# RWKV-7 hybrid decoder layer on eight cores: one ring over all eight PSUM banks in place of three rings

**Profile.** The page is one execution under the profiler, slowest core; times in us unless marked ns, Lnnn a source line. Parts: engine busy times, 40 slices in busy tenths (PEclk is TensorE's granted clock), DMA queues, the critical chain, the costliest instruction groups (busy, mean ns, idle before and its releaser), DMA issues.

```text
span 2875.4 us, 85670 instructions; the slowest of 8 cores (2853.9 to 2875.4 us)
## 1 busy us (share of the span) xinstructions
PE 2106.9 (73%) x35760; PEld 1301.7 (45%) x35760; DVE 1707.3 (59%) x2826; ACT 1670.1 (58%) x3312; POOL 688.9 (24%) x1152
## 2 busy tenths in 40 slices
PE   2677777777777777766677766746788477888897
PEld 1355555555555555645454544523344233333443
DVE  2666466655765576556666566642445275767684
ACT  3677677776776777766666666535544252535241
POOL 0332123221322123222212112102344520212121
PEclk9778787888878888877777777757999699999999
DMA  5100011000100000000000000141334870111101
GB/s 155 31 32 3 32 32 32 17 18 32 32 17 17 32 32 10 18 17 17 17 17 2 17 17 2 54 109 54 75 86 81 145 130 23 52 45 48 46 25 44
DMA packets 56922, 119.54 MB, mean 42 GB/s; under 512 B 6816, under 2 KB 30368, under 8 KB 56544
## 3 DMA queue, kind: packets, MB, share of 16 engines
q1 hardware_dynamic: 26016, 94.15, 9.7%
q0 software_dynamic: 30528, 19.90, 5.5%
HBM read 116.62 MB, written 17.30 MB: 47 GB/s over the span
## 4 chain that ended last, share of the span: by engine, by line
PE 41%; DVE 22%; ACT 21%; issue 11%; DMA 3%; POOL 1%; POOLq 1%; SPq 0%; DVEq 0%; ACTq 0%
PE pb L531 12%; PE pcq L564 7%; PE pcq L1680 4%; PE pb L542 2%; DVE NL L956 2%; ACT xsq L745 2%; PE pb L1225 2%; PE pb L1680 2%; PE pb L1294 2%; ACT NL L818 2%; PE pbf L514 1%; DVE hd L1777 1%; DVE cB L1777 1%; PE pbf L582 1%; POOL wu L1194 1%
## 5 line engine op out<-in xcount | busy, mean ns | idle before, releaser
L531 PE MATMUL pb<-uT,w_in_bf 128*128 128x256 bf16 (+2 forms) x1872 | 357.4, 351 | 47.5 <-ACT lwbuf L756 33.2
L531 PEld LDWEIGHTS pb<-uT,w_in_bf 128*128 128x128 bf16 x1872 | 187.5, 107 | 199.7 <-issue 105.7
L765 ACT ACTIVATE tmp<-pb,pc 128x256 f32<-128x256 f32 (+2 forms) x234 | 132.1, 568 | 247.6 <-PE pb L531 246.5
L967 DVE TENSOR_TENSOR TT<-pcq,TT 128x512 bf16<-128x512 f32 x325 | 209.3, 683 | 96.8 <-PE pcq L564 96.0
L564 PE MATMUL pcq<-NL 64*64 64x64 bf16 x9360 | 224.4, 207 | 44.1 <-DVE S L995 21.8
L564 PEld LDWEIGHTS pcq<-NL 64*64 64x64 bf16 x9360 | 200.2, 122 | 106.8 <-issue 100.5
L1062 POOL COPY carry<-tmp 128x1 f32<-128x1 f32 x234 | 43.5, 186 | 842.9 <-ACT tmp L765 842.2
L1672 PE MATMUL pcq<-u2T,wu 128*128 128x512 bf16 x936 | 220.0, 388 | 15.9 <-DVE hal L1775 12.3
L564 PE MATMUL pcq<-TT,NL 64*64 64x64 bf16 x5200 | 153.0, 208 | 84.1 <-ACT NL L818 43.8
L818 ACT ACTIVATE NL<-pcq 128x512 bf16<-128x512 f32 x325 | 190.3, 598 | 7.3 <-PE pcq L564 5.9
L564 PEld LDWEIGHTS pcq<-TT,NL 64*64 64x64 bf16 x5200 | 129.9, 123 | 119.5 <-issue 107.2
(11 more groups left out here) (253 smaller groups left out, 5246.4 us busy)
## 6 DMA issues: line engine op xcount, KB each, us to landing
xb<-xl SPq DMA_DIRECT2D x65, 512.0 KB, 4.3
hb<-hmid SPq DMA_DIRECT2D x33, 512.0 KB, 3.7
wu<-w_up POOLq DMA_DIRECT2D x176, 64.0 KB, 3.5
xbc<-xl SPq DMA_DIRECT2D x18, 512.0 KB, 7.8
hmid<-xrc SPq DMA_DIRECT2D x17, 512.0 KB, 3.5
out<-hb SPq DMA_DIRECT2D x16, 512.0 KB, 2.6
w_dn_bf<-w_down POOLq DMA_DIRECT2D x22, 256.0 KB, 21.0
kbuf<-w_in SPq DMA_DIRECT2D x4, 896.0 KB, 5.6
```

The costliest lines, as they stand in the source:

```text
L531: ins = e.matmul(b[:, 0:W], w_in[:, dk, cc * 128:(cc + 1) * 128], uT[:, dk, 0:W], start=(dk == 0), stop=(dk == 7))
L765: ins = e.activation(out=tmp[z % 2][:, 1:W + 1], in_=ringP["pj", t, cc][:, 0:W], func=AF.Copy, scale=pc[:, MU + cc:MU + cc + 1])
L967: ins = e.tensor_tensor(out=TT[x][n][:, :, :], in0=two(ringC["T", ch, lev]), in1=TT[x][o][:, :, :], op=ALU.add)
```

**Starting point.**

- median of 3 runs: 2876.07 us (2875.47 to 2876.13)
- profiled execution, its own time: 2876.98 us
- its span on the slowest core (core 7): 2875.4 us
- spans of the eight cores: 2853.9 to 2875.4 us
- TensorE busy, matmuls: 2106.9 us, 73% of the span
- VectorE busy: 1707.3 us, 59%
- ScalarE busy: 1670.1 us, 58%
- GpSimd busy: 688.9 us, 24%
- mean granted TensorE clock, core 7: 0.826 of full speed

**Computes.**

```python
def rwkv7_step(S, inp):
    r, w, k, v, a, b = inp
    sa = jnp.einsum('bhij,bhj->bhi', S, a)
    S = S * w[:, :, None, :] + sa[..., None] * b[:, :, None, :] + v[..., None] * k[:, :, None, :]
    y = jnp.einsum('bhij,bhj->bhi', S, r)
    return S, y
```

**Modification.** The three rings of the RWKV pass become one ring over all eight banks, `ringR`. Single takes go round the eight banks in TensorE's program order; a double take starts at an even bank (and skips one if the count is odd). The banks are declared as one tensor `pall`; the old names are views of it, so that the attention and FFN passes keep ringP, ringT and ringB on the same banks as before. bf16 transposes use a bank through a bitcast. Every other line of the diff changes only the ring that a take or a reader names.

```diff
-    pbank = [es.enter_context(nc.psum_tensor("pb%d" % i, [128, 512], F32)) for i in range(2)]
-    pcq = es.enter_context(nc.psum_tensor("pcq", [128, 4, 512], F32))
-    pbank += [pcq[:, i, :] for i in range(4)]
-    pbh = [es.enter_context(nc.psum_tensor("pbf%d" % i, [128, 1024], BF16)) for i in range(2)]
+    pall = es.enter_context(nc.psum_tensor("pall", [128, 8, 512], F32))
+    pcq = pall[:, 2:6, :]
+    pbank = [pall[:, i, :] for i in range(6)]
+    pbh = [pall[:, i, :].bitcast(BF16) for i in (6, 7)]
...
-    rings = (ringP, ringC, ringT, ringB)
+    ringR = Ring([pall[:, i, :] for i in range(8)], [pall[:, i:i + 2, :] for i in (0, 2, 4, 6)])
+    rings = (ringP, ringC, ringT, ringB, ringR)
...
-                    b = ringT.take(q, ("x", t, c), (u_Tv if c % 2 else u_Ta, (t, c)))
+                    b = ringR.take(q, ("x", t, c), (u_Tv if c % 2 else u_Ta, (t, c))).bitcast(BF16)
...
-                b = ringP.take(q, ("lw", t, hp), (s_lw, (t, hp)))
+                b = ringR.take(q, ("lw", t, hp), (s_lw, (t, hp)))
...
-                b = ringP.take(q, ("pj", t, cc), (pj, (t, cc)))
+                b = ringR.take(q, ("pj", t, cc), (pj, (t, cc)))
...
-            b = ringC.take(q, key, (freed, fkey))
+            b = ringR.take(q, key, (freed, fkey))
...
-                        b = ringT.take(q, ("tk", ch, z), (tk, (ch, 2 * z + 1)))
+                        b = ringR.take(q, ("tk", ch, z), (tk, (ch, 2 * z + 1))).bitcast(BF16)
...
-                b = ringC.take2(q, ("A", ch), (e_A, ch))
+                b = ringR.take2(q, ("A", ch), (e_A, ch))
```

More of the change, by code:

```diff
@@ L535, in prep @@
                 q.wait_ge(*lo_g[t])
-                b = ringP.take(q, ("gq", t, hp), (s_gq, (t, hp)))
+                b = ringR.take(q, ("gq", t, hp), (s_gq, (t, hp)))
                 p_gq.done(e.matmul(b[:, 0:W], gup[:, hp * 128:(hp + 1) * 128], sg_bf[:, 0:W], start=True, stop=True), (t, hp))
@@ L540, in prep @@
                 q.wait_ge(*k_sq[t, hp])
-                b = ringP.take(q, ("ss", t, hp), (k_ln, (t, hp)))
+                b = ringR.take(q, ("ss", t, hp), (k_ln, (t, hp)))
                 p_ks.done(e.matmul(b[:, 0:W], bones[:, :], rn[hp % 2][:, 0:W], start=True, stop=True), (t, hp))
@@ L545, in prep @@
                 q.wait_ge(*d_rk[t, hp])
-                b = ringP.take(q, ("bon", t, hp), (d_bon, (t, hp)))
+                b = ringR.take(q, ("bon", t, hp), (d_bon, (t, hp)))
                 p_bon.done(e.matmul(b[:, 0:W], bones[:, :], rkk[hp % 2][:, 0:W], start=True, stop=True), (t, hp))
@@ L673, in state @@
                 q.wait_ge(*e_S[u - 1])
-            b = ringC.take(q, ("S", u), (e_S, u))
+            b = ringR.take(q, ("S", u), (e_S, u))
             for h in range(8):
@@ L764, in prep @@
                     q.wait_ge(*pj_cy[PROJ_SEQ[z - 2]])
-                ins = e.activation(out=tmp[z % 2][:, 1:W + 1], in_=ringP["pj", t, cc][:, 0:W], func=AF.Copy, scale=pc[:, MU + cc:MU + cc + 1])
+                ins = e.activation(out=tmp[z % 2][:, 1:W + 1], in_=ringR["pj", t, cc][:, 0:W], func=AF.Copy, scale=pc[:, MU + cc:MU + cc + 1])
                 pj_tmp.done(ins._wait_ge(*p_pj[t, cc]), (t, cc))
@@ L776, in prep @@
                     q.wait_ge(*y_o[SBS[t - 2][0] + SBS[t - 2][1] - 1])
-                ins = e.activation(out=gq[p][:, hp, 0:W], in_=ringP["gq", t, hp][:, 0:W], func=AF.Copy)
+                ins = e.activation(out=gq[p][:, hp, 0:W], in_=ringR["gq", t, hp][:, 0:W], func=AF.Copy)
                 s_gq.done(ins._wait_ge(*p_gq[t, hp]), (t, hp))
@@ L790, in prep @@
                 c_ = gaps(clb[hp % 2], n)
-                ins = e.activation(out=r, in_=ringP["ss", t, hp][:, 0:W], func=AF.Ln, scale=2.0 ** 30, bias=kc[:, TINY:TINY + 1])
+                ins = e.activation(out=r, in_=ringR["ss", t, hp][:, 0:W], func=AF.Ln, scale=2.0 ** 30, bias=kc[:, TINY:TINY + 1])
                 k_ln.done(ins._wait_ge(*p_ks[t, hp]), (t, hp))
@@ L817, in delta @@
                     n = 1 - lev % 2
-                    ins = e.activation(out=L_[x][n], in_=two(ringC["L2", ch, lev]), func=AF.Copy)
+                    ins = e.activation(out=L_[x][n], in_=two(ringR["L2", ch, lev]), func=AF.Copy)
                     l_L.done(ins._wait_ge(*p_L2[ch, lev]), (ch, lev))
@@ L851, in norm_out @@
             else:
-                ins = e.activation(out=ysq, in_=two(ringC["var", ch]), func=AF.Ln, scale=1.0 / 64, bias=kc[:, GNE:GNE + 1])
+                ins = e.activation(out=ysq, in_=two(ringR["var", ch]), func=AF.Ln, scale=1.0 / 64, bias=kc[:, GNE:GNE + 1])
                 y_ln.done(ins._wait_ge(*p_var[ch]), ch)
@@ L908, in prep @@
                 q.wait_ge(*pj_c0[t, cc])
-                ins = e.scalar_tensor_tensor(out=dst, in0=ringP["pj", t, cc][:, 0:W], scalar=pc2[:, OMU + cc:OMU + cc + 1],
+                ins = e.scalar_tensor_tensor(out=dst, in0=ringR["pj", t, cc][:, 0:W], scalar=pc2[:, OMU + cc:OMU + cc + 1],
                                              in1=tmp[z % 2][:, 0:W], op0=ALU.mult, op1=ALU.add)
@@ L946, in prep @@
                 hp = {14: 0, 16: 1, 18: 2, 19: 3}[i]
-                ins = e.tensor_tensor(out=bon[p][:, hp, 0:W], in0=ringP["bon", t, hp][:, 0:W], in1=Vf[:, hp, 0:W], op=ALU.mult)
+                ins = e.tensor_tensor(out=bon[p][:, hp, 0:W], in0=ringR["bon", t, hp][:, 0:W], in1=Vf[:, hp, 0:W], op=ALU.mult)
                 d_bon.done(ins._wait_ge(*p_bon[t, hp]), (t, hp))
@@ L966, in delta @@
                     o, n = lev % 2, 1 - lev % 2
-                    ins = e.tensor_tensor(out=TT[x][n][:, :, :], in0=two(ringC["T", ch, lev]), in1=TT[x][o][:, :, :], op=ALU.add)
+                    ins = e.tensor_tensor(out=TT[x][n][:, :, :], in0=two(ringR["T", ch, lev]), in1=TT[x][o][:, :, :], op=ALU.add)
                     l_T.done(ins._wait_ge(*p_T[ch, lev]), (ch, lev))
@@ L998, in state @@
                 q.wait_ge(*e_ya[ch])
-                e_y.done(e.tensor_tensor(out=yt, in0=two(ringC["yb", ch]), in1=yt, op=ALU.add)._wait_ge(*p_yb[ch]), ch)
+                e_y.done(e.tensor_tensor(out=yt, in0=two(ringR["yb", ch]), in1=yt, op=ALU.add)._wait_ge(*p_yb[ch]), ch)
         def norm_out(ch, x, part):
@@ L1007, in norm_out @@
                     q.wait_ge(*y_o[ch - 1])
[L1008 removed]
+                y_c.done(e.scalar_tensor_tensor(out=yc, in0=two(ringR["mu", ch]), scalar=-1.0 / 64, in1=yt, op0=ALU.mult, op1=ALU.add)._wait_ge(*p_mu[ch]), ch)
             else:
```

57 lines of the change are left out of this document (28 added, 29 removed).

**Predicted.** No engine was full; TensorE mostly waited for PSUM copies whose results it didn't need. Gains of 77 + 70 + 9 + 3 + 1 = 160 us, plus 11 for the clock, made 171: 2876.98 - 171 = 2706 us, range 2640 to 2800.

**After the run.** Change in run time: -7.2%.

The changed kernel takes 2668.11 us (median of 4 runs), the kernel before 2876.1 beside it: ratio 0.928, 95% interval 0.926 to 0.931, or 208 us less. Forecast: 2706, range 2640 to 2800. The profiled run took 2666.74 us; its slowest core is core 3. Lines after 377 are one higher than before (in the kernels of the experiments by up to eleven more).

What follows compares the result with a forecast made beforehand.

Steps and rivals of the forecast that it cites:

- Passed waits, 0: TensorE in the RWKV pass: waits already passed are not issued again, 2622 to 2471; 0 to 30 us possible, 0 taken.
- A's middle: Middle of a typical four-chunk stretch, bound by TensorE: 5.2 us of bank waits go, 0.9 given back, 4.5 us gained.
- The clock's share: Projections in eleven four-chunk stretches: closing TensorE's pauses may raise its clock, 1 us per stretch, 11 us gained.
- A's start: Start of a typical four-chunk stretch, bound by ScalarE: wait on NL's mask becomes one on the V_tok copy; 0.3 us gained.
- A's end: End of a typical four-chunk stretch, bound by VectorE (36.4 of 40.6 us busy): 1.2 + 1.0 = 2.2 us gained.
- B's first part: First part of a late two-chunk stretch: 60% of 14.0 us of bank waits comes back, 8.4 us gained.
- Second part: Rest of a late two-chunk stretch, VectorE's: about half of a 3.5 us bank wait comes back, 1.6 us gained.
- Transition: Between the eleven four-chunk and seven two-chunk stretches: 7% of 132.29 us comes back, 9 us gained.
- Start-up: First 108 us of the kernel, taken to wait on weight DMAs: 1 us gained.
- copies are the bound: Rival, RWKV pass: bank waits turn into data waits on the same copies; gain only 20 to 90 us; chance 0.17.
- All of it, with the clock: Rival, RWKV pass: each part shrinks to its busiest engine, 2587 us at most gain; under 2660 us, chance 0.20.
- The sign that I named against it: RWKV pass: new waits of several us by T or level blocks on projections' readers or L813 would prove the forecast wrong.

Runs made afterwards that it cites:

- e4: The change's one common ring over four banks instead of eight, the other four unused in the RWKV pass; 2973 to 2979 us, 1.034 of the kernel before.
- c0: The kernel before, its three rings of two, four and two banks kept but on one declared PSUM tensor; ratio 0.999 to the kernel before.
- e2: Against the kernel before: chain and transposes share six banks, prep keeps its own two; 2799 to 2823 us, ratio 0.973.
- v1: The changed kernel with VectorE's product of t and ep done on one column of 512; 2650 to 2656 us, 0.921 of the kernel before.
- e1: Against the kernel before: prep and transposes share four banks, the chain keeps its own four; 2766 to 2773 us, ratio 0.959.
- f1: The changed kernel with six useless matmuls added before TensorE's wait for ScalarE's tanh; 2653 to 2662 us, 0.920 of the kernel before.

**Why the prediction was right, and where its terms were off.**

- **Waits on banks, not on data** (the premise): right. The three waits of the earlier trace rows are gone but for 1.7 us, and e4 brings such waits back.
- **Storage, 0**: right (c0). Passed waits, 0: not tried alone.
- **A's middle, 4.5 from waits and 1 of clock**: 6.0 as a mean, right in the sum and not in its parts. TensorE's idle time in the middle fell by 2.8 us (5.8 to 3.0), its busy time by 3.2 (33.9 to 30.7). Over the eleven stretches it is 41.2 of idle and 52.5 of busy time, where I had 77 from waits and 11 from the clock. I had no term for busy time but the clock's; the level blocks gave 21.2 us of it, which came with the chain's ring (e2). What came late next in the middle was the N copy, as forecast (0.6 us in the stretch shown), and also ScalarE's tanh (1.4 us, L523 on L771), which I had not seen. The clock's share came out at its size: the projections of the eleven stretches took 11.2 us less (200.70 to 189.50), forecast 11. I had picked that figure between 0 and 1.7 us a pair, so the match is luck. (The stretch shown lost 8.2; five of its 72 projection matmuls are missing from the record, so its busy time is not to be compared.)
- **A's start, 0.3, the wait renamed**: renamed to the line that I named, but in the eleven stretches alone, not in the late ones; 0.9 as a mean. **A's end, 2.2**: 1.6 as a mean, with VectorE at 36.16 us of 38.98; v1 bears the bound out in part.
- **B's first part, 8.4 from waits, nothing from the clock**: 10.5. TensorE's busy time fell by 4.9 (35.23 to 30.33, granted clock 0.74 to 0.87), so its idle time gave only 5.6: a term too high hid one left out. **Second part, 1.6**: 1.3.
- **Transition, 9**: 24.1, the term most wrong, 15 of the 39 us that the sum missed against the profiled run. I carried over A's 7% and worked out nothing from its own rows. They are below, before and after, the last four-chunk superblock's stretch and the one-chunk superblock's. In the second a single chunk's chain runs beside prep of a whole later superblock; it fell by 13.8 us. Prep's banks alone (e1) took the transition to 124.1, the chain's alone (e2) to 125.9; neither alone nor the two added up (8.2 and 6.4) make the whole.

```profile
1132.26:1203.73 71.47, 53.84 (x1816) 46.81 (x1813) 42.61 (x95) 56.46 (x135) 14.74 (x45) 0.86 0.06 16
1203.73:1264.55 60.82, 42.29 (x655) 29.35 (x653) 34.18 (x68) 36.91 (x85) 14.54 (x42) 0.70 0.04 13
```

```profile
1031.97:1093.21 61.24, 49.16 (x1819) 42.79 (x1813) 42.39 (x96) 54.35 (x135) 14.88 (x45) 0.95 0.06 16
1093.21:1140.21 47.00, 34.84 (x653) 26.52 (x654) 31.86 (x66) 35.40 (x83) 14.55 (x42) 0.83 0.05 20
```

- **Start-up, 1**: 6.6. I had put the stage down to weight DMAs and given no reason for the 1. Prep runs alone there, before on its own two banks, and the first sum over heads came at 82.59 us before, behind the reader of a projection (L909), and at 76.01 after, behind the instruction that makes its input (rn). With prep's ring alone (e1) the stage took 103 to 105 us on four cores, with the chain's alone (e2) 106 to 110 on eight, as before:

```profile
82.59 1.10 PE L542 MATMUL pb<-rn,bones 128*128 128x512 f32 x2 [1.58 <-DVE Vt L909]
```

```profile
76.01 1.10 PE L543 MATMUL pall<-rn,bones 128*128 128x512 f32 x2 [1.58 <-ACT rn L787]
```

- **The last stage**: attention and FFN, forecast unchanged at 994, took 989.
- **The rivals**: "copies are the bound" is out (a gain of 208 against its 20 to 90), though a part of the waits did turn into data waits (T and TA on VectorE's add, 27.5 to 87.6 us), the longest of them in A's end, where VectorE is the bound. "All of it, with the clock" was not reached (2668 for under 2660), but my reason against it does not hold. I had read two pairs' pauses as showing that such pauses don't set the clock. f1 fills one pause of 1.4 us a stretch and gains; the pause nearest a pair did not tell its clock. The Trainium skill ("TensorE: Matmul & The Clock Gate", A second HAM failure mode: psum-queue depth-cycling) describes such a case: cycling through PSUM banks with short idle times between groups makes the clock swing, and throughput falls below what one matmul's duration suggests. The rows agree (e1, with four banks for two: 15 us less for the same 792 matmuls).
- **The sign that I named against it**, T or level blocks on projections' readers or on the tk copies, came to 0.2 us in all. A relative of it came in small: W1 blocks and one T block wait 14.3 us in all for the bank of a sigmoid (L565 on L757), eight times up to 2.0 us, mostly in the late stretches, which gained all the same.

Open: of the 52.5 us by which TensorE's busy time fell in the eleven stretches, the projections are 11.2 (the clock, with prep's ring) and the level blocks 21.2 (for the most part the chain's ring); the rest was not divided. That the level blocks' matmuls are busy for less time at nearly the same mean duration would fit blocks that follow each other without a break and so overlap more; that reason is argued, not shown.

**What to carry to other kernels.**

When private rings make a wait that another engine's copy ends, ask how many takes of all users lie between a bank and its next use; one ring over all banks makes that number large for everybody, but a ring too short couples users that had nothing to do with each other. A list of waits prices idle time alone; here the busy time of the engine that waited fell by more than its idle time. Price each stage from its own rows: the terms that were carried over from another stage (the transition, B's first part) or not worked out (start-up) were the ones that missed most. Before a ScalarE operation is moved, look which function table is loaded where it goes.

**What the runs showed of the hardware that was not expected.**

Six matmuls without use, 0.24 us each, made the kernel faster by 11 us in eleven stretches. A VectorE product over one column took 0.64 us against 1.17 over 512. And the same code in the same superblock differs between cores with the granted clock: A's middle took 32.81 us on core 0 at 0.87, and on core 3 30.75 at 0.98:

```profile
623.79:654.54 30.75, 28.06 (x634) 16.99 (x633) 13.65 (x21) 24.08 (x43) 2.41 (x16) 0.98 0.01 3
```
